# A longer ring of raw weight slices in the mixing part of a transformer step, laid into the keys' room

## The diff under test

The ring has 20 slices in `mix` instead of 12. The eight new ones lie where the mLSTM's keys were (`k_ml`, in the tile "tokens"), whose last reader is GpSimd's weighting of them; so SyncE waits for the state's last update and then issues the four pairs, ahead of the store of the new state and of the bias tiles from the fourth on. Because of the longer ring, `mix` now also issues the loads up to the end of the out-projection and 14 slices of the up-projection; the last of them waits for the fifth low pair. In `finish` the ring grows by six more slices to the same 26, now laid over the right side's released room, keys included, and the two `gx` tiles lie in what is left of it. VectorE's wait for the own tokens in `finish` is placed behind the first four low pairs of that block.

```diff
@@ -71,7 +71,7 @@
 MV, MK, MQ, MO, AQ, AK, AV = range(7)
 MOD_ON_TENSOR = (1, 3)
 S, S_MIX, S_END = 9, 10, 14
-R, R_END = 12, 26
+R, R_MIX, R_END = 12, 20, 26
 WHOLE = (KT - 2, KT - 1)
 
 
@@ -142,8 +142,9 @@
     return LATE_PAIRS.index(i - i % 2)
 
 
-RAW_END = (PLACE["w", OUT_AT + S_MIX] + R) // 2
-PAIR_SLOT, PAIR_BEFORE = pair_slots((len(STREAM) + 1) // 2, ((0, R // 2), (RAW_END, R_END // 2)))
+RAW_MIX = (PLACE["m", 10, 0] + R) // 2
+RAW_END = RAW_MIX + (R_MIX + 2 * KT + S_MIX - R) // 2
+PAIR_SLOT, PAIR_BEFORE = pair_slots((len(STREAM) + 1) // 2, ((0, R // 2), (RAW_MIX, R_MIX // 2), (RAW_END, R_END // 2)))
 LATE_SLOT, LATE_BEFORE = pair_slots(len(LATE_PAIRS), ((0, S_MIX // 2), (S_MIX // 2, S_END // 2)))
 
 
@@ -209,13 +210,15 @@
 
     def grow(self, nc, ctx):
 
-        self.raw_more = ctx.enter_context(nc.sbuf_tensor("more_raw_slices", [P, R_END - R, BLK], F32))
+        space = ctx.enter_context(nc.sbuf_tensor("more_raw_slices", [P, TT * (MW + MH * HD)], F32, side="right"))
+        self.rest, space = space[:, (R_END - R) * BLK:], space[:, 0:(R_END - R) * BLK].rearrange("p (n m) -> p n m", m=BLK)
+        self.raw_more = space[:, R_MIX - R:, :]
         self.late_parts.append([ctx.enter_context(nc.sbuf_tensor(name, [P, S_END - S_MIX, BLK], F32R)) for name in ("more_high_slices", "more_low_slices")])
 
     def raw_at(self, place, n=1):
 
         at = 2 * PAIR_SLOT[place // 2] + place % 2
-        ring, at = (self.raw, at) if at < R else (self.raw_more, at - R)
+        ring, at = (self.raw, at) if at < R else (self.raw_mix, at - R) if at < R_MIX else (self.raw_more, at - R_MIX)
         return ring[:, at:at + n, :] if n > 1 else ring[:, at, :]
 
     def late_pair(self, q):
@@ -1075,6 +1078,7 @@
         ident = mats[:, MATS["ident"]]
         k_ml, v_ml, q_ml, kT, v_at, qT, rows, w_cols = (keep[n] for n in ("k_ml", "v_ml", "q_ml", "kT", "v_at", "qT", "rows", "w_cols"))
         w.late(nc)
+        w.raw_mix = keep["k_ml"]
         mixed = keep["mix"]
         NR = 3 * OWN + 2
         causal = sb("mx_causal", [P, 2, 2, OWN])
@@ -1168,15 +1172,15 @@
             sp.dma_start(io["new_k"], kT[:, :, 0:OWN]).then_inc(outs, 16)
             sp.dma_start(io["new_v"], v_at[:, 0:2, :]).then_inc(outs, 16)
             sp.dma_start(io["new_m"], keep["m_out"][:, :]).then_inc(outs, 16)
-            ahead = PLACE["m", MOD_BLOCKS - 2, 0] + R
+            ahead = PLACE["m", MOD_BLOCKS - 2, 0] + R_MIX
+            sp.wait_ge(state_done, N)
             w.load(sp, ahead // 2 * 2)
-            sp.wait_ge(state_done, N)
             sp.dma_start(io["new_state"], state[:, :, :, :]).then_inc(outs, 16)
             for n in range(UNITS):
                 if n + 3 < UNITS:
                     load_bias(n + 3)
                 w.load(sp, (ahead + sum(m < n for m in MOD_AT)) // 2 * 2)
-            w.load(sp, (ahead + 2 * KT) // 2 * 2)
+            w.load(sp, 2 * RAW_END)
             sp.wait_ge(outs, 64)
 
         @block.gpsimd
@@ -1514,7 +1518,7 @@
         u = [sb(f"fi_u{j}", [P, 4, OWN]) for j in range(2)]
         conv = [sb(f"fi_conv{j}", [P, 4, OWN]) for j in range(2)]
         h2_whole = sb("fi_h2_whole", [P, len(WHOLE), OWN])
-        gx = [sb(f"fi_gx{j}", [P, 2, OWN]) for j in range(2)]
+        gx = [w.rest[:, j * 2 * OWN:(j + 1) * 2 * OWN].rearrange("p (c n) -> p c n", c=2) for j in range(2)]
         g = sb("fi_g", [P, FT, 2, OWN], F32R)
         banks = [ctx.enter_context(nc.psum_tensor(f"fi_acc{j}", [P, 4, BLK], F32)) for j in range(2)]
         heads_turned = sem("fi_heads_turned")
@@ -1748,8 +1752,8 @@
                 at = slice(half * QT, (half + 1) * QT)
                 dve.wait_ge(heads_hi, half + 1)
                 dve.tensor_tensor(mixed[:, 0:HP, 1, at], turned_bank(half), mixed[:, 0:HP, 0, at].bitcast(F32), ALU.subtract).then_inc(heads_lo, 1)
+            w.late_low(dve, EARLY[:4])
             dve.wait_ge(x_in, 16)
-            w.late_low(dve, EARLY[:4])
             dve.wait_ge(w.released, OUT_AT + KT)
             gated(x1, range(4), banks[0], G1, x1_done, xo)
             w.late_low(dve, EARLY[4:6])
```

## The program it belongs to

```python
def layer(x, cvec, attend, latent, st_f, st_b, w_mod, b_mod, ...):
    sh1, sc1, g1, sh2, sc2, g2 = adaln(cvec, w_mod, b_mod)     # 6 x 1024 from silu(c) @ w_mod
    h = rmsnorm(x, norm1_g) * (1 + sc1) + sh1
    out, ak, av, st_f, st_b = mixer(h, w_in, ..., w_out, attend, latent, st_f, st_b)
    x = x + g1 * out
    h = rmsnorm(x, norm2_g) * (1 + sc2) + sh2
    x = x + g2 * conv_ffn(h, w_up, conv_w, conv_b, w_down)
    return x, ak, av, st_f, st_b
# mixer: h @ w_in -> 8-head attention with a position bias, and a 4-head mLSTM in both
# directions; their outputs side by side @ w_out. D_MODEL 1024, D_FF 2816.
```

## The kernel as it stood

| what | us |
|---|---|
| time before, median of 3 runs (496.62 to 512.46) | 496.89 |
| the profiled execution's own time | 497.84 |
| its span on the slowest core (the cores: 487.6 to 495.6) | 495.6 |
| TensorE busy | 461.7 (93%) |
| VectorE busy | 356.8 (72%) |
| ScalarE busy | 243.0 (49%) |
| share of 16 DMA engines' span, main queue | 56.2% |

### One profiled run, no edit

How to read it: one execution, slowest core, us unless ns; L and a number is a source line. 1 busy time by engine, 2 the same in 40 slices (tenths; PEclk the granted TensorE clock), 3 DMA queues, 4 the chain that set the end, 5 groups by cost and what they waited for, 6 DMA issues and landing times. The chain is left out here.

```text
span 495.6 us, 7714 instructions; the slowest of 8 cores (487.6 to 495.6 us)
## 1 busy us (share of the span) xinstructions
PE 461.7 (93%) x2881; PEld 392.1 (79%) x2881; DVE 356.8 (72%) x639; ACT 243.0 (49%) x416; POOL 54.4 (11%) x48
## 2 busy tenths in 40 slices
PE   0779899999999999999999989969899999999997
PEld 0214588888888998888778767659899999999997
DVE  2438798675888974670069986864677999999862
ACT  2546270533004764251133357764567777687740
POOL 0006151000000101221063100000000010111000
PEclk9987979999999999999999999997979999999999
DMA  7988829604465893423080136738958787778501
GB/s 222 332 263 294 237 104 260 229 0 171 132 209 169 263 332 128 127 91 124 0 190 1 41 95 174 202 113 274 334 222 292 248 289 244 271 261 274 231 1 50
DMA packets 26565, 92.87 MB, mean 187 GB/s; under 512 B 3220, under 2 KB 4116, under 8 KB 26016
## 3 DMA queue, kind: packets, MB, share of 16 engines
q1 hardware_dynamic: 25648, 90.41, 56.2%
q10 hardware_dynamic: 720, 1.45, 1.3%
q0 software_dynamic: 160, 0.52, 0.3%
HBM read 90.41 MB, written 1.96 MB: 186 GB/s over the span
## 5 line engine op out<-in xcount | busy, mean ns | idle before, releaser
L313 PE MATMUL fi_acc<-fi_h,late_high_slices 128*128 128x296 f32 x192 | 52.3, 356 | 2.0 <-DVE fi_h L1771 2.0
L858 DVE SCALAR_TENSOR_TENSOR pj_mod_acc<-raw_slices,keep_csilu,pj_mod_acc 128x512 f32<-128x512 f32 x56 | 42.6, 761 | 11.4 <-DMA raw_slices<-in_stream 5.5
L310 PE MATMUL fi_acc<-fi_h,late_low_slices 128*128 128x148 f32 x192 | 44.5, 240 | 0.0
L275 DVE TENSOR_TENSOR low_slices<-raw_slices,high_slices 128x512 fp32r<-128x512 f32 x53 | 35.1, 707 | 7.6 <-ACT high_slices L269 7.3
L313 PEld LDWEIGHTS fi_acc<-fi_h,late_high_slices 128*128 128x128 f32 x192 | 37.7, 197 | 2.1 <-DVE fi_h L1771 2.1
L269 ACT ACTIVATE high_slices<-raw_slices 128x512 fp32r<-128x512 f32 x58 | 34.6, 628 | 8.0 <-PE pj_unit L313 4.0
L310 PEld LDWEIGHTS fi_acc<-fi_h,late_low_slices 128*128 128x128 f32 x192 | 37.9, 200 | 0.0
L304 DVE TENSOR_TENSOR late_low_slices<-raw_slices,late_high_slices 128x1024 fp32r<-128x1024 f32 x25 | 30.2, 1221 | 8.6 <-ACT late_high_slices L297 8.1
L1579 POOL TENSOR_TENSOR fi_g<-fi_gx,fi_g 128x296 fp32r<-128x296 f32 x11 | 11.6, 1055 | 175.3 <-ACT fi_g L1708 175.3
L313 PE MATMUL fi_acc<-fi_g,late_high_slices 128*128 128x296 f32 x120 | 30.3, 341 | 0.0
L297 ACT ACTIVATE late_high_slices<-raw_slices 128x1024 fp32r<-128x1024 f32 x25 | 26.0, 1052 | 8.1 <-DMA raw_slices<-in_stream 6.2
(11 more groups left out here) (315 smaller groups left out, 1306.8 us busy)
## 6 DMA issues: line engine op xcount, KB each, us to landing
raw_slices<-in_stream SPq DMA_DIRECT2D x116, 512.0 KB, 6.0
more_raw_slices<-in_stream SPq DMA_DIRECT2D x35, 512.0 KB, 6.3
tokens<-in_xT SPq DMA_DIRECT2D x4, 1024.0 KB, 12.6
mx_bias<-in_bias SPq DMA_DIRECT2D x16, 192.0 KB
fi_x<-in_x_own SPq DMA_DIRECT2D x1, 592.0 KB, 5.3
mx_state<-in_start SPq DMA_DIRECT2D x1, 516.0 KB, 5.7
out_new_state<-mx_state SPq DMA_DIRECT2D x1, 516.0 KB
out_new_v<-values SPq DMA_DIRECT2D x1, 512.0 KB
```

The lines of the kernel that those rows point to most:

```text
L275: return eng.tensor_tensor(lo, self.raw_at(PLACE["w", i]), hi.bitcast(F32), ALU.subtract)
L310: low = lambda: pe.matmul(out[:, 0:n], a[1], b[:, 0, :], start=False, stop=False)
L313: mm = pe.matmul(out, a[0], b, start=first, stop=last)
L858: dve.scalar_tensor_tensor(out=to, in0=raw, scalar=csilu[:, k:k + 1], in1=to, op0=ALU.mult, op1=ALU.add).then_inc(w.mod_used, 1)
```

## Measured

The edit cost 1.0% of the run time.

The changed kernel takes 502.0 us (median) where the kernel before takes 497.17 us beside it: a ratio of 1.0101, 95% interval 1.0082 to 1.0121. It is slower by 1%, and outside the predicted range.

The account below looks back on a forecast made before the run. TensorE was taken to bound the kernel after 340 us. Gains of 2.8 us less 1.5 us charged gave 1.3 us faster, plus one chance in three of 3 us from the clock; forecast 495.2 us, range 491.5 to 498.0.

Parts of the forecast that it names:

- The forecast's own terms: Whole kernel: 2.8 us gained at mix's end and the step, 1.5 us charged at attention's start, sum 1.3 us faster.
- the 3 us for the clock: Step into the last block: a step shorter by 1.3 us may keep the granted clock up; chance one in three.
- the size of this wait: Attention's start: fourth bias tile lands near 292.5 us behind the weights, VectorE read it at 291.25 us; 1.5 us charged.
- The prediction's sentence on ending slower: Attention: loads of all eight cores crowd, bias tile 4 us late, later tiles queue behind weights; about 498.5 us.
- 0.4 us for one more load behind the fifth low pair: End of mix: SyncE must issue one more load behind the fifth low pair, costing 0.4 us.
- The gain: End of mix and step: raw pairs lie ready; 1.2 us first pair, 0.3 us smaller waits, 1.7 us last.
- Moving the wait for the own tokens is worth nothing: Last block: the move frees VectorE early, but TensorE wasn't waiting for it; zero.
- TensorE bounds the kernel after 340 us: Out-projection, last block: TensorE busy throughout with no wait for slices, so earlier raw slices gain little by themselves.

## Review

### Why the prediction was wrong

It forecast 495.2 us, 1.7 us faster than 496.89 us; the kernel took 502.0 us, slower by 1%. The forecast's own terms give 1.3 us, 495.6 us, and with a third of the 3 us for the clock 494.6 us; 495.2 us lies between the two and is not worked out.

**The main cause: a burst of weights in front of a tile that is wanted at once, 7.3 us.** With the longer ring, four pairs of raw slices, 2.1 MB, are issued when the mLSTM's last state update is done, ahead of the fourth bias tile of attention, in the same queue. VectorE waited 6.31 us for that tile on the slowest core, and the time between the third and the fourth bias addition rose from 1.3 us on every core to 4.4 to 7.7 us. With the pairs issued one by one behind the tiles, the gap was 1.3 us again and the kernel took 495.59 us, against 497.7 us for the kernel before on that chip: a ratio of 0.9955 in place of 1.0101. With the burst kept whole but issued behind the fourth tile, the fourth addition was on time and the fifth came 5.7 to 9.2 us after it instead of 2.9 us; that kernel took 504.85 us. So which tile waits follows from the order in the queue. How long it waits does not follow from the order alone: with the same order it was 4.4 us between the two additions on cores 0, 4 and 6 and 6.9 to 7.7 us on cores 1, 2, 5 and 7. The Trainium skill, page "DMA: Bandwidth & Descriptors", section "Queues, rings and completion order", says that on each DMA engine descriptors are consumed in ring order; these traces agree: the wait follows whichever tile was issued next behind the burst, 6.31 us for the fourth tile in the changed kernel and 6.81 us for the fifth with the fourth issued ahead of the burst.

**The step that failed: the size of this wait, 1.5 us charged and up to 8.2 us lost.** The prediction saw the burst and the tile behind it. It divided 2.8 MB by 314 GB/s, got 9 us, put the tile's landing near 292.5 us (9 us from 282.93 us is 291.9 us), 1.25 us behind the time at which VectorE had read it, and charged 1.5 us. Measured, the tile was read 14.7 us after the burst's first issue on the slowest core (295.28 less 280.56) and 11.4 us on core 0. Three things were left out:
- SyncE's own time. Four issues took it 3.88 us on the slowest core, so the tile was issued only at 285.18 us, 3.3 us after the first addition had freed its buffer (at 281.90 us). Single issues of a pair, between those of bias tiles, took 0.35 to 0.41 us when the pairs went out one by one.
- The queue's start. On the slowest core almost nothing moved for the first 3 us after the issue, and about 275 GB/s in the 12 us from 283.5 us on. The first 3 us fall into SyncE's 3.88 us and don't add to them.
- The clock after the wait. TensorE idled 5.78 us on the slowest core; the granted clock then fell to 0.67 in 295 to 300 us and to 0.83 in the next ten, and the gap between the fifth and sixth addition rose from 3.8 to 6.5 us. On cores 4 and 6, where TensorE idled 2.5 us and the clock stayed at 1.00, this gap was 3.9 us; on core 0, with the same idleness and the clock at 0.69 in 290 to 295 us, it was 5.2 us.

From the third to the sixth addition core 1 took 16.2 us where it took 8.0 us before: 8.2 us lost where 1.5 us were charged. Cores 4 and 6 lost least, 2.4 us. The prediction's sentence on ending slower named the mechanism, a tile 4 us late, but priced the end at 498.5 us.

**SyncE's work at the end of mix was mis-sized too.** The prediction charged 0.4 us for one more load behind the fifth low pair. But the longer ring leaves seven pairs for the end of mix, six of which go out only when the last modulation slice is used, and the block ends only when SyncE is through. On the slowest core three of them, 2.6 us, came after VectorE's last operation; over the cores 1.8 to 3.1 us lie between that operation and the next block, where 0.3 us lay before. With these loads left to the last block the kernel took 500.86 us, a ratio of 1.0056 in place of 1.0101, so they cost 2.2 us. A wait for slices was turned into a wait for their issue.

**The gain was right in kind, and half as large on most cores.** ScalarE's waits for raw slices at the end of mix are gone. Between the sixth addition and VectorE's last operation, that saved 0.8 to 3.3 us (median 1.5 us over the cores, from each core's timeline before and after). The prediction took 3.2 us, read from core 3, the core with the largest waits; there 3.3 us were saved. With both costs removed the gain stands free: 493.52 us, ratio 0.9908.

**The sum, on core 1:** 8.2 us lost from the third to the sixth addition, 1.6 us gained at the end of mix, 2.8 us lost at the step: 9.3 us between the first bias addition and the last block (48.53 to 57.87 us). It began attention 1.4 us later and was 1.6 us quicker in the last block, which makes its 9.1 us. The program's time rose by half of that, because the slowest core before had been another one, at 495.6 us.

**"Moving the wait for the own tokens is worth nothing" was wrong in this kernel.** The own tokens are issued behind the seven pairs and land 11.1 us after their issue on the slowest core, where they took 3.4 us on that core before. With the wait put back ahead of the low parts, VectorE stood 10.7 us before them, TensorE waited 3.1 us for low parts, and the kernel took 507.54 us, 1.0193 in place of 1.0101. The prediction judged this part by the old traffic.

**The clock.** One chance in three was given to the clock staying up at the step into the last block, worth 3 us. It did not stay up, but on core 0 it had fallen earlier (0.50 to 0.52 from 326 to 329 us) and was back at 1.00 from 330 us, so that core ran its last block at full clock from the start: from there to the second norm it took 20.8 us, where it took 24.0 us before. So the size was right. On the slowest core, with its 3.64 us of idleness, the clock was 0.71 and 0.78 around the step.

What held: TensorE bounds the kernel after 340 us. In the changed kernel it lacked no slice there; its one wait after the step on the slowest core is 2.0 us at the second norm, as in the kernel before.

### What to carry to other kernels

When a prefetch is made deeper, look at what is issued next in the same queue and how soon it is read: spread the bulk behind the small tiles that the next stage wants, one transfer per tile. Count the issues that a queue's engine must still make before a barrier, with the time of a back-to-back issue and not of a single one. Read a gain from the median core and a loss from the slowest: here waits differed by 3 us between cores.

### What was not expected of the hardware

One core of each neighbouring pair (0 and 1, 2 and 3, 4 and 5, 6 and 7) paid much more: cores 1, 2, 5 and 7 took 3.5 to 3.9 us to issue the four pairs, the others 1.8 us. In each pair it was the core that reached attention later by its own clock. Which core it is changes: in another execution of the changed kernel (501.94 us) cores 0, 2, 4 and 6 took 499.0 to 499.7 us and the other four 491.0 to 493.4 us. What the DMA engines moved on core 0 and then on core 1, in slices of 0.5 us from 278 us on each core's own clock, GB/s:

```profile
GB/s 0 0 147 238 369 418 393 418 410 319 262 197 147 328 377 395 429 390 404 303 154 43 154 258 80 0 0 68 154 215 12 104 307 123 139 328 401 139 0 0
```

```profile
GB/s 0 0 0 0 0 0 0 0 0 0 0 41 74 221 246 336 311 377 385 336 172 123 254 361 377 418 437 421 385 419 258 240 172 160 86 25 0 0 6 147
```

Core 0 issued at 278.09 us and was at 369 GB/s 2 us later; core 1 issued at 280.56 us and passed 200 GB/s only at 284.5 us, when core 0's first load was ebbing, if the two clocks agree. The Trainium skill, page "HBM Reference", section "Specifications (TRN2)", says that the two cores of a domain share its bandwidth, about 425 GB/s alone and 358 GB/s each with both streaming. Core 0's 418 GB/s agrees with the first; that the later core gets almost nothing at first is not what an even share would look like. The clocks of the cores are not aligned in the profiles, so this stays open.
